# One layer of a hybrid diffusion backbone: the output projection's tiles between the second gate's units, the second norm's shift and scale at the experts' evacuation, 18 converted experts, a ring of 11

## The chip, the cores and the metric

The kernel runs on the 8 NeuronCores of one Trainium2 chip, one sample of the batch on each core; the cores exchange nothing. A core has TensorE (PE in the profile), VectorE (DVE), ScalarE (ACT), GpSimd (Pool) and SyncE (SP), which run their own instruction streams and wait for each other on semaphores, and 16 DMA engines that all queues share. The metric is the device time in microseconds of the slowest core.

## The reference, cut to what matters

Per core there are 2048 latent tokens and 256 context tokens of width 1024.

```python
# token mixing
h  = modulate(rmsnorm(x, g1), sh1, sc1)              # adaLN: sh, sc, gate are (silu(c) @ w_ada + b_ada), six blocks of 1024
b, cg, xin, q, k, v, ga, gb = split_in(h @ w_in)
ya = (b * conv3(cg * xin)) @ w_a                     # short conv, width 512
yb = window_attention(rope(q), rope(k), v, k_ctx, v_ctx, sink) @ w_b
x  = x + g1 * ((sigmoid(ga) * ya + sigmoid(gb) * yb) @ w_o)
# channel mixing
h2 = modulate(rmsnorm(x, g2), sh2, sc2)
group  = top-1 of softmax(h2 @ w_group + b_group)              # 4 groups
ids    = top-2 of the group's 8 experts (h2 @ w_router + b_router)
y      = sum over the two experts: gate * ((silu(a) * u) @ w_down[e]),  a, u = split(h2 @ w_up[e])   # 32 experts, FF 256
x  = x + g2 * y
out = rmsnorm(x, final_g)
```

`modulate(h, shift, scale)` is `h * (1 + scale) + shift`.

## The kernel before, in words

The order of every engine is the order in which the code calls its helpers. `Sched` records each operation with what it reads and writes and adds the waits; nothing is reordered. `MM` and `TR` issue matmuls and transposes (lines 320 and 328 in the profile), `ACT` an activation (313), `TT`, `TS`, `STT`, `CP`, `RCP` DVE instructions (282, 286/288, 291, 297, 300), `gdma` a DMA from Pool's queue (333), which alone can convert f32 to bf16, `sdma` one from SP's (336). All large tiles lie in one buffer `s_B`, so most rows name only that. `ps` are the 8 banks of PSUM.

The stages of a core, with their place in the profiled execution:

1. Norm, transposes and evacuation of the tokens into `HT` (bf16, channels on partitions), keys, values and queries with rotary positions (0 to 180 us). `rs_calc` makes 1/rms from a sum of squares with a DVE instruction, Sqrt on ACT and a reciprocal on DVE.
2. The C/X stage (`cx_unit`, `conv`), 16 units of 16 matmuls, then 16 of 8 matmuls for B (180 to 317 us). Between them `m2_chunk(n, bank)` computes eight blocks of 512 columns of the adaLN vectors, chunks 2 to 7 in this stage. Each needs a 2 MB f32 block of `w_ada`, loaded by `m2_load` into the one buffer `mslot`, so the next load is issued when the chunk's matmuls are done. The results are broadcast rows in `MD`: `G1b`, `B2b`, `A2b`, `G2b`. `precast(1)` converts one expert's weights from f32 to bf16, DRAM to DRAM (`w_cast`); it is called four times here.
3. Attention with the first gate's units interleaved (317 to 464 us), six more `precast` calls.
4. The second gate: 32 units of 12 matmuls, ACT Tanh, `STT` and `TT` into `mT`, with four pairs of banks; from unit 4 on eight products `wof = w_o * gate` on DVE, of `w_o` read by SP (464 to 557 us).
5. Output projection (557 to 695 us), a pipelined loop over 16 tiles of 128 tokens. `wo_mm` does 16 matmuls and adds x; `wo_sq` sums the squares; `wo_norm` multiplies by 1/rms and `A2b` on DVE and adds `B2b` on Pool, and stores the row to `h_rows`; `n2_tr` transposes the row, `n2_router` multiplies it with the router's weights. After each four tiles `route(q)` finds experts and slots in about 30 small DVE steps with a few matmuls in their midst, and Pool writes eight dispatches to `slot_list`.
6. Dispatch (695 to 762 us): SP reads the list, Pool gathers the first rows.
7. 34 experts' rounds (32 and two for overflow) of up to 256 rows: `st_T` transposes two gathered tiles into `xgT`, `st_up`, Silu, `st_down`, scatter-add to `acc_rows` (762 to 1127 us). `wload(s)` fills a ring of 9 weight buffers; experts 22 to 31 come converted, over SP, all others as f32 over Pool, where `gather` and `scatter` are queued as well.
8. Final norm and output (to 1189 us).

The loop of stage 5 and the first lines of the experts' rounds are

```python
for t in range(22):
    ...wo_mm(t); wo_norm(t - 1); wo_sq(t); n2_tr(t - 3); n2_router(t - 4); route((t - 4) // 4)
for s_ in range(4, NB):
    wload(s_)
sdma(slst, list_d ..., lkeys, ...)
```

## Time and profile before

| | us |
|---|---|
| median of three runs (1186.72, 1195.77, 1254.72) | 1195.77 |
| the profiled execution | 1190.21 |
| its span, slowest core (core 0) | 1188.7 |
| spans of the other cores | 1149.2 to 1185.5 |
| TensorE busy | 736.6 (62%) |
| DVE busy | 565.1 (48%) |
| ACT busy | 323.6 (27%) |
| Pool busy | 365.5 (31%) |
| mean granted clock of TensorE on core 0 | 0.833 |

The profile shows the slowest core. "PEclk" or "granted clock" is the share of full speed that TensorE was given. An idle time stands in brackets with what ended it. The span is 1.5 us shorter than the execution's time.

### The profile page before, as it was taken

How to read it: one execution, taken by the hardware profiler on the slowest of the kernel's cores; microseconds unless marked ns; L12 is line 12 of the kernel's file. 1: busy time of each engine (PE TensorE's matmuls, PEld its weight loads, DVE VectorE, ACT ScalarE, POOL GpSimd, SP SyncE). 2: the span in 40 equal slices, each digit the busy share in tenths (PEclk: the TensorE clock that was granted, in tenths of full speed). 3: DMA queues.
4: the chain of work that ended last, by engine and by line, in shares of the span. 5: the costliest groups of instructions: out<-in, count | busy, mean ns of one | idle time of the engine just before them, and what ended most of it. 6: DMA issues, size and time to landing. Idle time of an engine off the chain costs nothing. (4 is left out here: it accounts for less than half of the span.)

```text
span 1188.7 us, 15525 instructions; the slowest of 8 cores (1149.2 to 1188.7 us)
## 1 busy us (share of the span) xinstructions
PE 736.6 (62%) x4858; PEld 431.6 (36%) x4936; DVE 565.1 (48%) x986; ACT 323.6 (27%) x580; POOL 365.5 (31%) x322
## 2 busy tenths in 40 slices
PE   0132998775999999999666100365555766879600
PEld 0131643332455554444333100243343544557500
DVE  0133595251488888645766460042222333446534
ACT  0334322130266764223432200111111111112143
POOL 2010000000154552000465431153333444567500
PEclk9985999796999999999887655587777788889955
DMA  8799046799663545303844639689999989985469
GB/s 126 214 232 193 5 92 108 104 131 123 94 109 55 89 79 116 144 1 149 285 116 96 167 64 167 138 145 179 170 176 173 178 219 249 246 200 104 65 208 359
DMA packets 48790, 174.37 MB, mean 147 GB/s; under 512 B 14903, under 2 KB 15287, under 8 KB 42688
## 3 DMA queue, kind: packets, MB, share of 16 engines
q0 software_dynamic: 28160, 102.32, 51.8%
q1 hardware_dynamic: 20544, 71.00, 17.9%
q8 instruction: 43, 0.70, 0.3%
q14 instruction: 43, 0.35, 0.1%
HBM read 224.56 MB, written 72.91 MB: 250 GB/s over the span
## 5 line engine op out<-in xcount | busy, mean ns | idle before, releaser
L320 PE MATMUL ps<-s_B 128*128 128x512 bf16 (+3 forms) x3668 | 633.3, 334 | 22.7 <-DVE s_B L282 7.8
L320 PEld LDWEIGHTS ps<-s_B 128*128 128x128 bf16 (+1 forms) x3744 | 345.9, 101 | 300.4 <-issue 91.3
L313 ACT ACTIVATE s_B<-ps 128x512 bf16<-128x512 f32 (+3 forms) x384 | 217.5, 616 | 634.5 <-PE ps L320 362.8
L328 PE MATMUL ps<-s_identb,s_B 128*128 128x128 bf16 x816 | 78.1, 267 | 282.6 <-DMA s_B<-h_rows,s_slst 164.3
L282 DVE TENSOR_TENSOR s_B<-ps,s_B 128x512 f32<-128x512 f32 (+2 forms) x160 | 105.7, 672 | 170.0 <-PE ps L320 154.3
L328 PEld LDWEIGHTS ps<-s_identb,s_B 128*128 128x128 bf16 x816 | 67.7, 121 | 293.6 <-issue 290.4
L961 POOL DMA_INDIRECT acc_rows<-s_B,s_slst x64 | 102.9, 1608 | 58.8 <-DVE s_B L291 27.8
L291 DVE SCALAR_TENSOR_TENSOR s_B<-ps,s_slst,s_B 128x512 f32<-128x512 f32 x128 | 89.6, 746 | 39.6 <-DMA acc_rows<-s_B,s_slst 24.3
L297 DVE COPY s_B<-ps 128x1024 bf16<-128x1024 bf16 (+2 forms) x36 | 23.9, 666 | 161.6 <-PE ps L328 156.7
L282 POOL TENSOR_TENSOR s_B<-s_B,s_m 128x512 bf16<-128x512 bf16 x60 | 68.1, 1154 | 72.4 <-ACT s_B L313 72.2
L313 ACT ACTIVATE s_B<-s_B 128x1024 bf16<-128x1024 f32 (+2 forms) x58 | 54.5, 940 | 116.0 <-DMA s_B<-x 61.9
L947 POOL DMA_INDIRECT s_B<-h_rows,s_slst x64 | 66.9, 1045 | 44.4 <-DMA s_slst<-slot_list 25.0
L282 POOL TENSOR_TENSOR s_B<-s_B 128x1024 bf16<-128x1024 f32 x16 | 37.6, 2358 | 115.1 <-DVE s_stat L288 103.3
L282 DVE TENSOR_TENSOR s_B<-s_B 128x512 bf16<-128x512 bf16 (+8 forms) x124 | 59.0, 486 | 12.2 <-DMA s_B<-wo 0.6
L291 DVE SCALAR_TENSOR_TENSOR s_B<-s_B,ps 128x512 bf16<-128x512 f32 x64 | 44.0, 688 | 39.4 <-PE ps L320 38.3
L300 DVE RECIPROCAL s_dnr<-s_dnr 128x256 f32<-128x256 f32 x32 | 56.1, 1753 | 3.6 <-DVE s_dnr L282 0.5
L836 POOL DMA_INDIRECT slot_list<-s_pay,s_posi x32 | 34.6, 1080 | 57.0 <-DVE s_stat L288 33.7
L291 DVE SCALAR_TENSOR_TENSOR s_B<-s_B,s_stat 128x1024 f32<-128x1024 f32 x32 | 45.8, 1430 | 12.1 <-POOL s_B L282 6.9
L333 POOL DMA_DIRECT2D s_B<-win x8 | 4.5, 564 | 139.3 <-PE ps L320 139.0
L333 POOL DMA_DIRECT2D s_B<-wmoe x22 | 13.7, 635 | 102.7 <-PE ps L320 102.7
L333 POOL DMA_DIRECT2D s_B<-wada x12 | 6.5, 552 | 115.9 <-PE ps L320 115.9
L320 PE MATMUL ps<-s_B,s_scb 128*128 128x512 bf16 x63 | 21.6, 500 | 33.0 <-DMA s_B<-wada 32.8
...
## 6 DMA issues: line engine op xcount, KB each, us to landing
s_B<-wmoe POOLq DMA_DIRECT2D x22, 1536.0 KB, 32.7
...
w_cast<-wmoe POOLq DMA_DIRECT2D x10, 1536.0 KB, 16.8
s_B<-w_cast SPq DMA_DIRECT2D x10, 1536.0 KB, 21.2
s_B<-wada POOLq DMA_DIRECT2D x12, 1024.0 KB, 15.2
...
```

Of the source, the lines that this page charges most:

```text
L282: S.op(eng, lambda e: e.tensor_tensor(out=out, in0=a, in1=b, op=op), aps(a, b) + list(xr), [out])
L291: S.op("dve", lambda e: e.scalar_tensor_tensor(out=out, in0=a, scalar=s, in1=b, op0=op0, op1=op1), aps(a, s, b), [out])
L297: S.op(eng, lambda e: e.tensor_copy(out=out, in_=a), [a], [out])
L300: S.op("dve", lambda e: e.reciprocal(out=out, in_=a), [a], [out])
L313: S.op("act", lambda e: e.activation(out=out, in_=a, func=func, **kw), aps(a, scale, bias), aps(out, accum))
L320: ins = e.matmul(o, lhsT=l, rhs=r, start=s0, stop=s1)
L328: ins = e.transpose(o, i_, identb[:])
L333: S.op("pool", lambda e: e.dma_start(out=out, in_=in_), rd, wr, dma=key)
L836: S.op("pool", lambda e, pc=pc, pp=pp: e.indirect_dma_start(out=list_d, out_offset=bass.IndirectOffsetOnAxis(ap=pc, axis=0), in_=pp, in_of ...
L947: S.op("pool", lambda e, h=h, col=col: e.indirect_dma_start(out=xg[i][h], out_offset=None, in_=h2_d, in_offset=bass.IndirectOffsetOnAxis(a ...
L961: S.op("pool", lambda e, h=h, col=col: e.indirect_dma_start(out=acc_d, out_offset=bass.IndirectOffsetOnAxis(ap=col, axis=0), in_=yb[i][h], ...
```

## The change

- **Order of the output projection.** `gb_unit(i)` is one unit of the second gate, now with two pairs of banks. From unit 9 on the tiles of the output projection stand between the units: `wo_mm(t)` behind unit 2t + 9, `n2_tr(t)` behind unit 2t + 10, `n2_router(t)` behind unit 2t + 11, `route(0)` and `route(1)` behind units 17 and 25. Tiles 12 to 15 and the rest of the routing follow. The eight products for `wof` stand behind units 0 to 7.
- **Second norm.** `wo_mm` now also does the sum of squares, `rs_calc`, and a Copy on ACT that scales by 1/rms alone; Pool's addition and DVE's product are gone. Shift and scale of the second norm are computed as columns (`B2`, `A2`, chunks 2 to 5 of `m2_chunk` in another form). They are applied in `st_T`, by four ACT and four DVE instructions of 256 columns in place of one of each with 1024, and folded into the router's weights and bias by `router_fold`.
- **Norm statistics.** The mean is taken by the Square's scale and the epsilon is the Sqrt's bias, so that `rs_calc` has one DVE instruction less.
- **Conversions.** 18 experts in place of 10 (3 to 10, and the even ones from 12 to 30). Two are issued late in stage 2, ten in stage 3, six in stage 4. The others stay f32 loads.
- **Ring of 11** weight buffers in place of 9. Five loads are issued behind the last unit (three f32, two bf16) and six behind the last `route` (all bf16). The list is read from ACT's queue, and the Silu table is asked for behind it.

The diff, cut to its core (most of the addresses, the new inputs, names and bank columns left out):

```diff
-NPC = 10
+NPC = 18
...
-        _pc = [NE - NPC]
+        PRE = list(range(3, 11)) + list(range(12, 12 + 2 * (NPC - 8), 2))
+        _pc = [0]
...
         def rs_calc(dst, src):
-            TS(dst, src, 1.0 / D, 1e-6, ALU.mult, ALU.add)
-            ACT(dst, dst, AF.Sqrt)
+            ACT(dst, src, AF.Sqrt, bias=stat[:, 105:106])
             RCP(dst, dst)
...
         def m2_chunk(n, bk):
             w = mslot.rearrange("p (k n) -> p k n", n=512)
+            if 2 <= n < 6:
+                lst = []
+                for j in range(4):
+                    for k in range(8):
+                        lst.append((ps[bk][:, 2 * j:2 * j + 2], w[:, k, j * 128:(j + 1) * 128], scb[:, k, :], k == 0, k == 7))
+                MM(lst)
+                c0 = (n - 2) * 8
+                TT(B2[:, c0:c0 + 8], ps[bk][:, 0:8], bad2[:, c0:c0 + 8], ALU.add)
+                return
...
+        def router_fold(bk):
+
+            STT(A2[:], B2[:, 16:32], 1.0, ng2s[:], ALU.add, ALU.mult)
+            CP(B2h[:, 0:16], B2[:, 0:16])
+            TT(B2h[:, 16:32], B2[:, 0:16], B2h[:, 0:16], ALU.subtract)
+            CP(wrtr, wrtf)
+            for k in range(8):
+                TS(wrt[:, k, :], wrtf[:, k, :], A2[:, 2 * k:2 * k + 1], None, ALU.mult)
+            MM([(ps[bk][:, 0:36], B2h[:, h * 16 + 2 * k:h * 16 + 2 * k + 1].to_broadcast([128, 128]), wrtr[:, k, :], h == 0 and k == 0, h == 1 and k == 7)
+                for h in range(2) for k in range(8)])
+            TT(brtb[:], ps[bk][:, 0:36], brtb[:], ALU.add)
...
-            precast(1)
+            if j == 3:
+                precast(1)
...
-            if i % 5 == 1 and i < 28:
+            if i % 3 == 1 and i < 30:
                 precast(1)
...
-        for i in range(32):
+
+        def gb_unit(i):
             oc, c = i % 8, i // 8
-            b0 = (2 * i) % 8
+            b0 = (2 * i) % 4
...
         def wo_mm(t):
             xb = xw[t % NXS]
+            b0 = 4 if t < 12 else (0, 2, 4, 0)[t - 12]
...
             sdma(acc_d[t * 128:(t + 1) * 128, :], xb, [xb], [("acc", t)], ("acc", t % NXS))
-
-        def wo_rs1(t):
-            TS(rstd2[:, t:t + 1], ss2[:, t:t + 1], 1.0 / D, 1e-6, ALU.mult, ALU.add)
-            ACT(rstd2[:, t:t + 1], rstd2[:, t:t + 1], AF.Sqrt)
-
-        def wo_norm(t):
-            RCP(rstd2[:, t:t + 1], rstd2[:, t:t + 1])
-            STT(nt2[t % 2], xw[t % NXS], rstd2[:, t:t + 1], A2b, ALU.mult, ALU.mult)
-            TT(hrow[t % NH], nt2[t % 2], B2b, ALU.add, eng="pool")
-            sdma(h2_d[t * 128:(t + 1) * 128, :], hrow[t % NH], [hrow[t % NH]], [("h2d", t)], ("hrow", t % NH))
-
-        def wo_sq(t):
-            ACT(hrow[t % NH], xw[t % NXS], AF.Square, accum=ss2[:, t:t + 1])
+            hr = hrow[t % NH]
+            ACT(hr, xb, AF.Square, scale=RD, accum=ss2[:, t:t + 1])
+            rs_calc(rstd2[:, t:t + 1], ss2[:, t:t + 1])
+            ACT(hr, xb, AF.Copy, scale=rstd2[:, t:t + 1])
+            sdma(h2_d[t * 128:(t + 1) * 128, :], hr, [hr], [("h2d", t)], ("hrow", t % NH))
+            xw_load(t + NXS)
...
+        for i in range(32):
+            gb_unit(i)
+            if i < 8:
+                TT(wof[:, i, :], wos[:, i * 1024:(i + 1) * 1024], G1b, ALU.mult)
+            if i == 8:
+                for t in range(6, NXS):
+                    xw_load(t)
+            if i >= 10 and i % 2 == 0:
+                n2_tr((i - 10) // 2)
+            if i >= 9 and i % 2 == 1:
+                if i >= 11:
+                    n2_router((i - 11) // 2)
+                    if (i - 11) // 2 % 4 == 3:
+                        route((i - 11) // 8)
+                wo_mm((i - 9) // 2)
+            if i in (2, 7, 12, 16, 20, 24):
+                precast(1)
+        for s_ in range(5):
             wload(s_)
-        sdma(slst[:, :].rearrange("p (h e) -> p h e", h=2), list_d[0:CAP * NE, :].rearrange("(h p e) o -> p h (e o)", h=2, p=128), lkeys, [slst[:]], "lst")
+        n2_tr(11)
+        wo_mm(12)
+        n2_router(11)
+        wo_mm(13)
+        route(2)
+        n2_tr(12)
+        wo_mm(14)
+        n2_router(12)
+        n2_tr(13)
+        wo_mm(15)
+        n2_router(13)
+        n2_tr(14)
+        n2_router(14)
+        n2_tr(15)
+        n2_router(15)
+        route(3)
+        for s_ in range(5, NB):
+            wload(s_)
+        S.op("act", lambda e: e.dma_start(out=slst[:, :].rearrange("p (h e) -> p h e", h=2), in_=list_d[0:CAP * NE, :].rearrange("(h p e) o -> p h (e o)", h=2, p=128)), lkeys, [slst[:]], dma="lst")
+        ACT(stat[:, 104:105], stat[:, 104:105], AF.Silu)
...
         def st_T(s):
             i = s % 2
-            for h in range(2):
-                TR([(psb[TB[h]][:, k * 128:(k + 1) * 128], xg[s % NG][h][:, k * 128:(k + 1) * 128]) for k in range(8)])
...
+            for q in range(2):
+                TR([(psb[TB[q]][:, (k % 4) * 256 + h * 128:(k % 4) * 256 + (h + 1) * 128], xg[s % NG][h][:, k * 128:(k + 1) * 128])
+                    for k in range(4 * q, 4 * q + 4) for h in range(2)])
+                for k in range(4 * q, 4 * q + 4):
+                    src = psb[TB[q]][:, (k % 4) * 256:(k % 4 + 1) * 256]
+                    if q == 0:
+                        ACT(xgT[i][:, k, :], src, AF.Identity, scale=A2[:, 2 * k:2 * k + 1], bias=B2[:, 2 * k:2 * k + 1])
+                    else:
+                        TS(xgT[i][:, k, :], src, A2[:, 2 * k:2 * k + 1], B2[:, 2 * k:2 * k + 1], ALU.mult, ALU.add)
```

How the change moves instructions, in rows of the built programs:

Pool's queue in the C/X stage before (`wada` are the adaLN blocks, `w_cast` the conversions, `wa` the weight of the first gate's branch):

```order
L333 DMA s_B<-wada 128x4096
L333 DMA w_cast<-wmoe 384x2048
L333 DMA s_B<-wada 128x4096 x2
L333 DMA s_B<-wa 128x4096
L333 DMA w_cast<-wmoe 384x2048
L333 DMA s_B<-wada 128x4096
L333 DMA w_cast<-wmoe 384x2048
L333 DMA s_B<-wada 128x4096
L333 DMA w_cast<-wmoe 384x2048
```

and with the change:

```order
L339 DMA s_B<-wada 128x4096 x3
L339 DMA s_B<-wa 128x4096
L339 DMA s_B<-wada 128x4096 x2
L339 DMA w_cast<-wmoe 384x2048
L339 DMA s_B<-win 128x4096
L339 DMA w_cast<-wmoe 384x2048
L339 DMA s_B<-wb 128x4096
```

No conversion stands between two `wada` loads any more; the first one is behind the last of them.

DVE at the start of the second gate before (`128x512` pairs are the two instructions of a unit, `128x1024` the products for `wof`):

```order
L286 TENSOR_SCALAR s_B<-s_B 128x1024
L291 SCALAR_TENSOR_TENSOR s_B<-s_B,ps 128x512
L282 TENSOR_TENSOR s_B<-s_B 128x512
L291 SCALAR_TENSOR_TENSOR s_B<-s_B,ps 128x512
L282 TENSOR_TENSOR s_B<-s_B 128x512
L291 SCALAR_TENSOR_TENSOR s_B<-s_B,ps 128x512
L282 TENSOR_TENSOR s_B<-s_B 128x512
L291 SCALAR_TENSOR_TENSOR s_B<-s_B,ps 128x512
L282 TENSOR_TENSOR s_B<-s_B 128x512
L291 SCALAR_TENSOR_TENSOR s_B<-s_B,ps 128x512
L282 TENSOR_TENSOR s_B<-s_B 128x512
L282 TENSOR_TENSOR s_B<-s_B 128x1024
```

and with the change:

```order
L292 TENSOR_SCALAR s_B<-s_B 128x1024
L297 SCALAR_TENSOR_TENSOR s_B<-s_B,ps 128x512
L288 TENSOR_TENSOR s_B<-s_B 128x512
L288 TENSOR_TENSOR s_B<-s_B 128x1024
L297 SCALAR_TENSOR_TENSOR s_B<-s_B,ps 128x512
L288 TENSOR_TENSOR s_B<-s_B 128x512
L288 TENSOR_TENSOR s_B<-s_B 128x1024
L297 SCALAR_TENSOR_TENSOR s_B<-s_B,ps 128x512
L288 TENSOR_TENSOR s_B<-s_B 128x512
L288 TENSOR_TENSOR s_B<-s_B 128x1024
```

The first product stands behind the first unit's pair.

TensorE from the second gate into the output projection before (units and first tile in one row of 448; `s_identb` are `n2_tr`'s transposes, `s_wrt` the router's products):

```order
L320 MATMUL ps<-s_B 128x512 x448
L328 MATMUL ps<-s_identb,s_B 128x128 x8
L320 MATMUL ps<-s_B 128x512 x16
L328 MATMUL ps<-s_identb,s_B 128x128 x8
L320 MATMUL ps<-s_wrt,s_B 128x36 x8
L320 MATMUL ps<-s_B 128x512 x16
L328 MATMUL ps<-s_identb,s_B 128x128 x8
L320 MATMUL ps<-s_wrt,s_B 128x36 x8
```

and with the change, from the same place:

```order
L326 MATMUL ps<-s_B 128x512 x148
L334 MATMUL ps<-s_identb,s_B 128x128 x8
L326 MATMUL ps<-s_B 128x512 x12
L326 MATMUL ps<-s_wrt,s_B 128x36 x8
L326 MATMUL ps<-s_B 128x512 x28
L334 MATMUL ps<-s_identb,s_B 128x128 x8
L326 MATMUL ps<-s_B 128x512 x12
L326 MATMUL ps<-s_wrt,s_B 128x36 x8
L326 MATMUL ps<-s_B 128x512 x28
```

Between the transposes and the router's product of a tile stands one unit (12), between the product and the next transposes a tile and a unit (28).

ACT there, with the change (`x11` ends the Tanh of units 0 to 9; `s_B,s_stat<-s_B` is a Square, `s_stat<-s_stat` a Sqrt, `s_B<-s_B,s_stat` the scaling Copy, `128x512` a Tanh, `s_B<-ps 128x1024` the evacuation of `n2_tr`):

```order
L319 ACTIVATE s_B<-ps 128x512 x11
L319 ACTIVATE s_B,s_stat<-s_B 128x1024
L319 ACTIVATE s_stat<-s_stat 128x1
L319 ACTIVATE s_B<-s_B,s_stat 128x1024
L319 ACTIVATE s_B<-ps 128x512
L319 ACTIVATE s_B<-ps 128x1024
L319 ACTIVATE s_B<-ps 128x512
L319 ACTIVATE s_B,s_stat<-s_B 128x1024
L319 ACTIVATE s_stat<-s_stat 128x1
L319 ACTIVATE s_B<-s_B,s_stat 128x1024
```

A Sqrt stands between the Tanh of one unit and that of the next in every pair of units.

## Rows read from the trace of the kernel before

**Rows 1.** Windows by stage: us, busy us (instructions) by engine, clock, DMA share, GB/s.
```profile
197.00:300.00 103.00, 69.74 (x278) 29.35 (x283) 36.95 (x53) 18.08 (x26) 5.92 (x11) 0.83 0.91 119
...
557.00:695.00 138.00, 71.33 (x505) 38.13 (x510) 83.69 (x218) 46.69 (x78) 66.26 (x44) 0.75 0.63 177
...
804.00:938.00 134.00, 77.92 (x519) 55.22 (x530) 40.27 (x58) 15.62 (x19) 53.37 (x45) 0.74 1.02 172
```

**Rows 2.** Waits of TensorE, 100 to 330 us: total, times, longest.
```profile
PE ps L320 <- DMA s_B<-wada: 32.8, 4, 10.9
```

**Rows 3.** The tile `wada`: its loads' time to landing.
```profile
DMA to landing us min/median/max: 8.6/15.2/45.6
```

**Rows 4.** Timeline of TensorE, 95 to 330 us: start, duration, instruction, idle before.
```profile
227.19 3.57 PE L320 MATMUL ps<-s_B,s_scb 128*128 128x512 bf16 x8 [7.38 <-DMA s_B<-wada]
...
244.54 1.89 PE L320 MATMUL ps<-s_B,s_scb 128*128 128x512 bf16 x8
```

**Rows 5.** Timeline, 462 to 500 us: the first product for `wof`.
```profile
483.22 1.23 DVE L282 TENSOR_TENSOR s_B<-s_B 128x1024 bf16<-128x1024 f32 x1 [0.64 <-DMA s_B<-wo]
```

**Rows 6.** Timeline, 695 to 860 us: the dispatch.
```profile
709.46 2.77 POOL L333 DMA_DIRECT2D s_B<-wmoe  x5
...
710.87 0.38 SPq L336 DMA_DIRECT2D s_slst<-slot_list  x1
...
737.26 1.06 POOL L947 DMA_INDIRECT s_B<-h_rows,s_slst  x1 [25.03 <-DMA s_slst<-slot_list]
...
761.73 1.87 PE L328 MATMUL ps<-s_identb,s_B 128*128 128x128 bf16 x16 [66.33 <-DMA s_B<-h_rows,s_slst]
```

**Rows 7.** Timeline of TensorE, 545 to 700 us: tiles and a `route`.
```profile
592.65 0.26 PE L320 MATMUL ps<-s_B,s_umb 128*128 128x128 bf16 x1 [10.87 <-DVE s_B L294]
...
598.63 3.61 PE L320 MATMUL ps<-s_B 128*128 128x512 bf16 x16
...
611.32 1.01 PE L328 MATMUL ps<-s_identb,s_B 128*128 128x128 bf16 x8 [4.97 <-POOL s_B L282]
...
612.41 5.67 PE L320 MATMUL ps<-s_B 128*128 128x512 bf16 x16
```

**Rows 8.** Groups by line and form, whole span: busy us, mean ns, idle before.
```profile
L313 ACT ACTIVATE s_B<-s_B 128x1024 bf16<-128x1024 f32 x50 | 52.8, 1057 | 103.4 <-DMA s_B<-x 61.9 <-DVE s_stat L300 24.3 <-DVE s_B L282 9.4
L313 ACT ACTIVATE s_B<-ps 128x1024 bf16<-128x1024 bf16 x50 | 50.9, 1020 | 243.2 <-PE ps L328 226.3 <-issue 11.5 <-PE ps L320 5.4
...
L313 ACT ACT_TABLE_LOAD x12 | 15.4, 1283 | 55.6 <-DMA s_B<-acc_rows 23.9 <-DVE s_stat L288 17.3 <-DVE s_B L282 7.3
...
L313 ACT ACTIVATE s_stat<-s_stat 128x1 f32<-128x1 f32 x32 | 6.4, 201 | 9.3 <-DVE s_stat L300 5.3 <-DVE s_stat L288 4.0
...
L313 ACT ACTIVATE s_B<-ps,s_B,s_A 128x256 bf16<-128x256 bf16 x4 | 1.9, 564 | 2.3 <-PE ps L328 2.3
```

**Rows 9.** Timeline of TensorE, 940 to 1075 us: a wait and what followed.
```profile
973.24 5.17 PE L320 MATMUL ps<-s_B 128*128 128x512 bf16 x39 [0.33 <-DVE s_B L282]
...
1066.16 1.05 PE L328 MATMUL ps<-s_identb,s_B 128*128 128x128 bf16 x16 [3.30 <-DMA s_B<-h_rows,s_slst]
1067.36 6.76 PE L320 MATMUL ps<-s_B 128*128 128x512 bf16 x39
```

**Rows 10.** DMA queues, 804 to 938 us: packets, MB, share of 16 engines.
```profile
q0 software_dynamic: 5606, 23.00, 101.8%
...
s_B<-wmoe POOLq DMA_DIRECT2D x9, 1536.0 KB, 22.9
```

**Rows 11.** DMA queues, 970 to 1050 us.
```profile
q1 hardware_dynamic: 3507, 13.82, 56.5%
q0 software_dynamic: 3657, 6.35, 40.1%
```

**Rows 12.** Timeline of Pool, 860 to 1100 us: first gathers, three experts apart.
```profile
1075.18 1.07 POOL L947 DMA_INDIRECT s_B<-h_rows,s_slst  x1 [0.30 <-issue]
...
1095.19 1.07 POOL L947 DMA_INDIRECT s_B<-h_rows,s_lov  x1 [0.30 <-PE ps L320]
```

143 lines of the change are left out of this document (60 added, 83 removed).

## The prediction

> **What bounds the kernel now.** I read the stage table first. No engine is the bound of the whole: each stage has its own, and five matter here [rows 1]. In the C/X stage (197 to 300 us) TensorE is busy 69.7 of 103 us. The table of waits names the cause: 32.8 us for the four `w_ada` blocks [rows 2]. In the attention stage and the second gate's units it is TensorE itself. In the output projection (557 to 695) it works 71.3 of 138 us at a granted clock of 0.75. From 695 to 762 it does nothing: the dispatch, which has rows of its own below. In the experts' first part (804 to 938) the DMA share is 1.02 and TensorE is at 77.9 of 134; it waits for gathered rows. So waits are moved or removed here, and I follow TensorE's order through each stage. Each term is set against the profiled execution: 1188.7 us of span, 1190.2 us with what lies around it, a little under the median of 1195.8.
>
> **Conversions out of the C/X stage.** In the Pool queue a conversion of 3 MB stands between each pair of `w_ada` blocks, and the block behind it lands late. The smallest time to landing of such a block is 8.6 us [rows 3]. Without a conversion ahead, TensorE reaches chunk 3 and chunk 4 two units after the load is issued (about 6.5 us), chunk 7 four short units after (7 us), chunks 5 and 6 four full units after (13 us or more). The waits left are 2 + 1.5 + 2 = 5.5 us instead of 32.8: 27 less. After each wait the engine also ran at its lower level: eight matmuls took 3.57 us, where they took 1.89 with no wait before them [rows 4]; four times 1.7 is 7 us. The new router fold puts a short DVE chain and 16 small matmuls there, 2 us. Together **-32** (between -22, if the loads take longer than their minimum, and -36). The two conversions that stay there stand behind the last `w_ada` load. The attention stage gets ten in place of six; its TensorE order is unchanged, its DMA is half idle, so nothing. The 1 MB less of broadcast rows at the start, where the token loads wait for DMA, is worth **-3** (0 to -5).
>
> **Start of the second gate.** Before, the products for `wof` (1.23 us each) began with unit 4; the first ran as `w_o` landed, at 483.2, after a wait of only 0.6 us [rows 5]. Now the first stands behind unit 0 on DVE, and with two pairs of banks in place of four TensorE stops when it reaches unit 3, until 483.2 + 1.2 + 0.7 for the next evacuation = about 485.4. From there I count to the last matmuls of the last `route`, which ended before at 761.7 - 66.3 = 695.4 [rows 6]: 210 us.
>
> **Units and tiles interleaved.** Sixteen 128x512 matmuls take 3.61 us [rows 7], so a unit (12) takes 2.7, and a tile with its transposes and router product 4.3 (starts overlap). 29 units and 16 tiles are 78 + 69 = 147 us, plus 2 for the start at the low level. Then the waits. In a pair, tile t is followed by one unit and then by the transposes of the same tile, which need its normalised row. That chain, from the tile's last matmul: addition 0.8, Square 1.25, the table for Sqrt 1.28, Sqrt 0.2, reciprocal 0.3, Copy 1.25, handing over 0.5 = 5.6 us [rows 8]. The table is new there: Tanh stands between any two tiles, so Sqrt has to load its own each time (12 loads are in the whole trace now). The unit hides 2.7 of it; 2.9 us stay, in 11 pairs: 32. After tile 11 no unit follows, 5.6. The four `route` calls keep their place, straight ahead of their own matmuls: 10.9 each [rows 7], 44 before and now. Behind tile 15 come two rows' evacuations and the last chain, 5. An idle stretch of 3.3 us was followed by 39 matmuls in 6.76 us, and those take 5.2 where TensorE didn't idle [rows 9]; after 5.0 us sixteen took 5.67 instead of 3.61 [rows 7]. So 1.6 us for each of 11 pairs and of five other waits: 26. Sum: 147 + 2 + 32 + 6 + 44 + 5 + 26 = 262 against 210, **+52**. What is gained (a Pool addition of 2.4 us per tile, and its queueing behind dispatches, the waits of 5.0 us) is contained in that difference. Bounds: +27 with none of the 26, +75 if each chain is 2 us longer.
>
> **Dispatch.** Before, the list was read at 710.9, behind five f32 expert loads in the same engines; it landed with 737.3, and the gathers stood behind the same loads: TensorE waited 66.3 us [rows 6]. Now the three f32 loads are issued as unit 31 ends, some 80 us earlier, and the six bf16 ones when tile 15's row is stored, about 14 us before the last `route`'s matmuls. Six times 5.1 us (below) is 31, so they end 17 us after them, just as the list read is issued (710.9 - 695.4 = 15.5, unchanged: eight dispatches on Pool). The list then needs 3 us, two gathers 2.6 to issue and some 4 to land: 15.5 + 2 + 3 + 2.6 + 4 = 27. **-39** (between -44 and -12, the latter if the bf16 loads hold up list and gathers as the f32 ones did).
>
> **Experts.** Between 804 and 938 nine experts with an f32 load each used the Pool queue's DMA for 101.8% of 134 us: 14.9 us per expert [rows 10]. Between 970 and 1050 the bf16 loads took 56.5% of 80 us, 45 us for 13.8 MB or 8.8 experts, 5.1 each, and the gathers and scatters of nine 40.1%, 3.6 each: 8.8 us per expert [rows 11]. With no load an expert takes (1095.2 - 1075.2) / 3 = 6.7 us [rows 12]. Before: 13 x 14.9 + 10 x 8.8 + 2 x 10 for the overflow loads + 9 x 6.7 = 362, and from the first transposes to the last evacuation it was 362. After, with a ring of 11: 11 x 14.9 + 10 x 8.8 + 20 + 11 x 6.7 = 346, -16. The eight 256-wide evacuations of an expert take 1.9 us on ACT where one took 1.02 [rows 8]; the down projection's 1.7 us of matmuls hide most, I add 2 us. **-14** (-20 to 0). The dropped additions in the final norm: -1, since output DMA ends last.
>
> Sum: -32 - 3 + 52 - 39 - 14 - 1 = -37, from 1190.2 to **1153 us**.
>
> **The rivals.** (1) *Slower: TensorE stays at its low level through the interleaved stage.* If a wait of 3 us in every pair keeps it from rising, the 10 us of matmuls in a pair become 20: 11 x (10 - 1.6) = +92, so 1245. It decides from +3.4 us per pair beyond my sum (37 / 11). For it: the stage clock of 0.75 now, with such waits. Against: after 5.0 us of wait it was back within one tile [rows 7, 9]. 7%. (2) *A table switch costs more than its row.* The row of a load is 1.28 us and nothing idle is seen behind it; should the engine also stand empty for as long as the load takes, another 1.3 us would lie in the chains of 14 tiles, and as much before each Tanh, partly hidden: +20, 1173. 12%. The Trainium skill, "ScalarE: Activation LUTs", section "What ACT_TABLE_LOAD costs", gives a load of 1283 ns, as the trace has, and a drain of about as much again for every switch; its rule to group calls by table set speaks against this interleaving; what stands behind a load shows no such drain in this trace's rows. (3) *The list and gathers still queue*: the bf16 loads start later or run slower beside eight cores' traffic, and half of the old wait stays: +23, 1176. 13%. (4) *The wait for `w_ada` stays in part*, as two MB need more than 8.6 us when other cores convert: +14, 1167. 8%. (5) *The interleaving costs less*: TensorE doesn't fall in a 3 us wait and the row chain is shorter, +27 instead of +52: 1128. For it: an idle stretch of 3.3 us was followed by 16 transposes at full speed before the slow matmuls [rows 9]. 18%. The forecast itself: 42%.
>
> **How the numbers follow.** About 2% is what a measurement of this kernel can tell from no change; 2% below 1190.2 is 1166. Below it lie the fifth case, most of the forecast's own spread (0.37 of 0.42) and a part of the fourth and second (0.09): 0.64. Above 1214 lies the first with a little of the third: 0.09. The rest is 0.27. The range runs from 1124 (the fifth case with a little more) to 1182 (the third and second with their bounds) and leaves out the first case and some 0.1 more.
>
> **What would show it.** Right: no wait of TensorE for `w_ada` over 3 us; in the gate stage some 24 further table loads, a wait of about 3 us before the transposes of tiles 0 to 10, one of about 10 us on DVE for `w_o` near the start, and four of 11 us for `route`; 25 to 30 us between the last `route` and the first expert; 346 us for the experts. The last `route` would come about 15 us later after the span's start than now, the first expert 20 to 25 us earlier. Wrong: a granted clock of 0.6 or less in the interleaved stage, waits for gathers of over 10 us at the experts' start, or experts that still take 15 us each when the load ahead is bf16.

## The result, and the profile after

The changed kernel took 1183.63 us (median of 20 runs), the kernel before 1191.03 beside it: a ratio of 0.9945 (95% interval 0.992 to 0.997). Some executions of every kernel run slower as a whole, with a lower granted clock on one die, and all ratios here are of the others alone. The forecast was 1153 us and the range began to fail at 1182. So the change is worth half a per cent where 3% was forecast.

The profiled execution spans 1185.3 us against 1188.7. Each stage can be timed on all eight cores from five marks in the trace: the first and the last VectorE instruction on `s_dnr` (the attention stage), the cast into `s_ovn` (right behind the last route), the first transposes of gathered rows, the last addition that uses `s_lov`, and the end. Means of the eight cores, in us:

| stage | before | after | change | slowest core | forecast |
|---|---|---|---|---|---|
| up to the attention stage | 317.9 | 290.1 | -27.8 | -26.7 | -35 |
| attention | 145.6 | 145.6 | 0 | 0 | 0 |
| gate, tiles, routes | 230.6 | 294.0 | +63.4 | +65.8 | +52 |
| dispatch | 55.3 | 24.7 | -30.6 | -39.7 | -39 |
| experts | 357.5 | 354.3 | -3.2 | -8.0 | -14 |
| end | 65.4 | 68.0 | +2.6 | +5.2 | -1 |

The slowest core is core 0 before and core 4 after; its changes sum to -3.4 and the forecast's to -37. Of the 34 missing, 14 lie in the gate stage, 8 ahead of attention, 6 in the experts and 6 at the end. The stages of single cores differ by several us, so differences of a few us between two traces are read from the means.

TensorE's waits ahead of the attention stage, 100 to 330 us, answer to [rows 2] (total, times, longest):

```profile
PE ps L326 <- DMA s_B<-wada: 10.2, 3, 4.6
PE ps L326 <- DVE s_wrt L292: 3.9, 1, 3.9
```

32.8 us for `w_ada` became 10.2 (4.1 to 10.3 on the eight cores, 7.2 on the mean), and the router fold, a new short chain on VectorE, takes 3.9.

The start of the second gate on TensorE (start, duration, instruction, idle before):

```profile
445.67 2.75 PE L326 MATMUL ps<-s_B 128*128 128x512 bf16 x12 [1.60 <-DVE s_B L297]
464.18 1.86 PE L326 MATMUL ps<-s_B 128*128 128x512 bf16 x4 [15.76 <-DVE s_B L297]
483.31 24.05 PE L326 MATMUL ps<-s_B 128*128 128x512 bf16 x100 [17.27 <-DMA s_B<-win]
510.18 0.61 PE L334 MATMUL ps<-s_identb,s_B 128*128 128x128 bf16 x8 [2.83 <-ACT s_B L319]
510.62 2.75 PE L326 MATMUL ps<-s_B 128*128 128x512 bf16 x12
...
522.39 1.01 PE L334 MATMUL ps<-s_identb,s_B 128*128 128x128 bf16 x8 [2.77 <-ACT s_B L319]
523.20 3.92 PE L326 MATMUL ps<-s_B 128*128 128x512 bf16 x12
...
536.13 1.01 PE L334 MATMUL ps<-s_identb,s_B 128*128 128x128 bf16 x8 [2.77 <-ACT s_B L319]
```

The first wait, of 15.8 us, is the foreseen one: VectorE stands before `w_o` and can't evacuate unit 3. Behind it is one that was not foreseen, 17.3 us for the load of GB1, the weight of units 4 and up. The weight was issued at 435.8; the issues of 425 to 450 us (KB each, median us to landing) are:

```profile
w_cast<-wmoe POOLq DMA_DIRECT2D x4, 1536.0 KB, 92.6
s_B<-wo SPq DMA_DIRECT2D x1, 4096.0 KB, 24.6
...
s_B<-win POOLq DMA_DIRECT2D x1, 1024.0 KB, 47.3
```

GB1 took 47.3 us to land (42.6 to 48.5 on the eight cores). In the kernel before, the same two loads, issued between 440 and 475 us, took

```profile
s_B<-wo SPq DMA_DIRECT2D x1, 4096.0 KB, 18.8
...
s_B<-win POOLq DMA_DIRECT2D x1, 1024.0 KB, 15.8
```

The rows with `x8` in the timeline are the transposes of a tile: from 510 on a pair of units takes 13.7 us (522.39 to 536.13), with a wait of 2.8 us in each. After the first such wait twelve matmuls took 2.75 us as before it, after the next ones 3.9.

ScalarE's row chain in a pair:

```profile
517.92 1.06 ACT L319 ACTIVATE s_B<-s_B 128x1024 bf16<-128x1024 f32 x1 [4.58 <-DVE s_B L288]
518.89 0.19 ACT L319 ACTIVATION_READ_ACCUMULATOR s_B<-s_B 128x1 f32 x1
519.15 1.28 ACT L319 ACT_TABLE_LOAD   x1
520.44 0.29 ACT L319 ACTIVATE s_stat<-s_stat 128x1 f32<-128x1 f32 x1
521.10 1.15 ACT L319 ACTIVATE s_B<-s_B,s_stat 128x1024 bf16<-128x1024 f32 x1 [0.36 <-DVE s_stat L306]
522.26 1.28 ACT L319 ACT_TABLE_LOAD   x1
523.55 1.51 ACT L319 ACTIVATE s_B<-ps 128x512 f32<-128x512 f32 x2
```

Square, a table load, Sqrt, the reciprocal on VectorE (inside the 0.36), Copy: it is the chain that the forecast added up. Windows of 76, 25, 50 and 134 us (busy us by engine, clock, DMA share, GB/s) answer to [rows 1]:

```profile
197.00:273.00 76.00, 61.90 (x354) 27.80 (x353) 33.13 (x60) 17.49 (x25) 4.37 (x8) 0.89 0.58 94
350.00:375.00 25.00, 25.00 (x171) 12.62 (x169) 22.29 (x32) 17.54 (x40) 14.58 (x15) 1.00 0.97 117
450.00:500.00 50.00, 18.55 (x71) 7.56 (x72) 17.76 (x24) 3.58 (x6) 0.00 (x0) 0.62 1.00 187
804.00:938.00 134.00, 88.76 (x650) 61.82 (x649) 55.26 (x105) 29.74 (x59) 66.26 (x54) 0.83 0.96 206
```

In the attention stage the transfers are now full, 0.97 of all 16 engines' time. The same window of the kernel before, of which the forecast showed no row:

```profile
350.00:375.00 25.00, 24.52 (x171) 13.15 (x172) 22.22 (x34) 16.81 (x38) 13.17 (x13) 1.00 0.43 77
```

The dispatch, which answers to [rows 6]:

```profile
753.32 0.39 ACTq L932 DMA_DIRECT2D s_slst<-slot_list  x1
...
757.53 1.04 POOL L985 DMA_INDIRECT s_B<-h_rows,s_slst  x1 [8.92 <-issue]
...
761.13 1.87 PE L334 MATMUL ps<-s_identb,s_B 128*128 128x128 bf16 x16 [26.36 <-DMA s_B<-h_rows,s_slst]
```

TensorE waits 26.4 us here in place of 66.3; 27 was forecast. Core 4 is the best of the eight in this: the others wait 29.7 to 37.5 us.

### The profile page after: what moved, and what is told of

It is laid out like the page before. It is cut to its first block and busy times, and to the rows that moved or that the text cites. A ratio compares the mean times of both kernels' runs of the same rounds, so it can differ in the third digit from the quotient of the medians.

```text
span 1185.3 us, 16012 instructions; the slowest of 8 cores (1164.4 to 1185.3 us)
## 1 busy us (share of the span) xinstructions
PE 757.3 (64%) x5048; PEld 432.4 (36%) x5048; DVE 551.3 (47%) x1047; ACT 400.2 (34%) x717; POOL 324.8 (27%) x305
## 5 line engine op out<-in xcount | busy, mean ns | idle before, releaser
L326 PE MATMUL ps<-s_B 128*128 128x512 bf16 (+3 forms) x3744 | 672.7, 343 | 80.9 <-DVE s_B L294 30.7
L326 PEld LDWEIGHTS ps<-s_B 128*128 128x128 bf16 (+1 forms) x3744 | 350.5, 103 | 380.5 <-issue 176.1
L319 ACT ACTIVATE s_B<-ps 128x512 bf16<-128x512 f32 (+4 forms) x350 | 181.8, 577 | 368.0 <-PE ps L326 332.3
L334 PE MATMUL ps<-s_identb,s_B 128*128 128x128 bf16 x816 | 72.8, 259 | 213.7 <-DVE s_B L292 89.5
L334 PEld LDWEIGHTS ps<-s_identb,s_B 128*128 128x128 bf16 x816 | 63.7, 118 | 223.9 <-issue 223.4
L319 ACT ACTIVATE s_B<-ps,s_B,s_A 128x256 bf16<-128x256 bf16 (+1 forms) x156 | 78.6, 584 | 152.4 <-PE ps L334 113.6
L294 DVE TENSOR_SCALAR s_B<-ps,s_A,s_B 128x256 bf16<-128x256 bf16 (+1 forms) x156 | 55.5, 418 | 110.3 <-PE ps L334 59.7
L288 DVE TENSOR_TENSOR s_B<-s_B 128x512 bf16<-128x512 bf16 (+8 forms) x124 | 53.4, 441 | 27.3 <-DMA s_B<-wo 16.2
L306 DVE RECIPROCAL s_stat<-s_stat 128x1 f32<-128x1 f32 (+2 forms) x37 | 6.1, 166 | 118.4 <-ACT s_stat L319 112.3
L319 ACT ACT_TABLE_LOAD x30 | 38.5, 1283 | 51.6 <-DMA s_B<-acc_rows 24.9
L339 POOL DMA_DIRECT2D s_B<-wmoe x14 | 8.5, 606 | 120.0 <-PE ps L326 120.0
## 6 DMA issues: line engine op xcount, KB each, us to landing
s_B<-wmoe POOLq DMA_DIRECT2D x14, 1536.0 KB, 16.5
s_B<-wada POOLq DMA_DIRECT2D x12, 1024.0 KB, 10.4
acc_rows<-s_B SPq DMA_DIRECT2D x16, 512.0 KB, 11.1
s_B<-acc_rows SPq DMA_DIRECT2D x16, 512.0 KB, 13.7
```

The costliest lines, as they stand in the source:

```text
L288: S.op(eng, lambda e: e.tensor_tensor(out=out, in0=a, in1=b, op=op), aps(a, b) + list(xr), [out])
L294: S.op(eng, lambda e: e.tensor_scalar(out=out, in0=a, scalar1=s1, scalar2=s2, op0=op0, op1=op1), aps(a, s1, s2), [out])
L306: S.op("dve", lambda e: e.reciprocal(out=out, in_=a), [a], [out])
L319: S.op("act", lambda e: e.activation(out=out, in_=a, func=func, **kw), aps(a, scale, bias), aps(out, accum))
L326: ins = e.matmul(o, lhsT=l, rhs=r, start=s0, stop=s1)
L334: ins = e.transpose(o, i_, identb[:])
```

## Experiments

Fourteen kernels ran. What each did to the stages, in us, means of eight cores from one trace each (the first five columns), and its time against the kernel before:

| kernel | up to attention | gate to route | dispatch | experts | mean span | ratio (95% interval) |
|---|---|---|---|---|---|---|
| before | 317.9 | 230.6 | 55.3 | 357.5 | 1172.3 | |
| after | 290.1 | 294.0 | 24.7 | 354.3 | 1176.7 | 0.9945 (0.992 to 0.997) |
| 1 attention's last casts late | 288.2 | 273.8 | 32.9 | 346.1 | 1153.6 | 0.991 (0.988 to 0.995) |
| 2 gate's casts late | 288.6 | 288.0 | 32.9 | 346.0 | 1166.2 | 1.002 (0.998 to 1.007) |
| 3 transposes later | 288.9 | 256.6 | 26.4 | 345.1 | 1129.5 | 0.973 (0.964 to 0.981) |
| 4 one-piece evacuation | 287.3 | 292.3 | 22.5 | 352.6 | 1166.6 | 0.994 (0.989 to 0.999) |
| 5 before, casts moved | 288.9 | 229.4 | 55.2 | 358.9 | 1143.1 | 0.976 (0.967 to 0.985) |
| 6 start mended | 289.3 | 244.6 | 34.2 | 349.6 | 1129.5 | 0.962 (two runs) |
| 7 no interleaving | 290.3 | 293.2 | 19.2 | 346.7 | 1161.2 | 0.995 (0.991 to 0.999) |
| 8 route in slices | 288.5 | 252.7 | 31.9 | 345.6 | 1128.3 | 0.973 (0.968 to 0.978) |
| 9 casts spread | 288.1 | 249.3 | 33.9 | 347.3 | 1130.7 | 0.966 (0.956 to 0.976) |
| 10 7, mended | 288.4 | 305.7 | 17.3 | 349.8 | 1173.2 | 1.009 (1.004 to 1.013) |
| 11 before, 18 casts | 288.3 | 268.1 | 16.1 | 351.9 | 1135.6 | 0.973 (two runs) |
| 12 no gate casts | 290.9 | 235.5 | 25.8 | 387.3 | 1149.2 | 0.987 (0.980 to 0.995) |
| 13 same, in order | 289.9 | 242.3 | 16.5 | 384.0 | 1142.7 | 0.990 (0.979 to 1.000) |
| 14 x loads later | 289.0 | 247.5 | 33.8 | 349.7 | 1131.0 | 0.966 (two runs) |

For 6, 11 and 14 there is no interval: two runs of each count (1140.1 and 1141.6 us; 1152.4 and 1154.6; 1142.5 and 1146.3), set here against the median of the kernel before (1186.1, 1186.1 and 1184.6). Attention took 145.6 us in all of them. The mean span comes from one trace, the ratio from the slowest core in several runs, and the two need not agree. "Cast" is a conversion here. The expert code of 1, 2, 3, 6, 8, 9 and 14 is that of the changed kernel: their 345 to 350 us, beside 354 in its own trace, show how far one trace of this stage can be trusted.

**1 and 2: why GB1 lands late.** Of the ten conversions in the attention stage the last three were moved behind (1), or the four at the gate's start (2).

```diff
-            if i % 3 == 1 and i < 30:      # 1, attention stage
+            if i % 3 == 1 and i < 21:
-            if i in (2, 7, 12, 16, 20, 24):   # gate stage; 2: (20, 21, 22, 23, 24, 25)
+            if i in (2, 7, 12, 16, 20, 24, 26, 28, 30):
                 precast(1)
```

> The changed kernel, with the last three of the ten conversions of the attention stage (units 22, 25, 28) moved to units 26, 28 and 30 of the second gate; the four conversions at the start of the gate stay. Read from the changed kernel: the weights GB1 are issued at 435.8 us and land at 483.3, and TensorE waits 17.3 us for them at unit 4. Theory (backlog): GB1 stands in the Pool queue behind conversions that are not yet worked off. Then it lands within 20 us of its issue, the wait at unit 4 goes (the 15.8 us for w_o before unit 3 stays), and the stretch from the last attention unit to the list of counts, 290 to 300 us on the eight cores, shortens by 12 to 17 us; the time by about 15, ratio to the kernel before about 0.982. Rival (engines): w_o, the token loads and the four conversions issued within 3 us of GB1 fill the engines. Then GB1 still takes over 40 us and nothing changes.

> The changed kernel, with the four conversions that are issued in one go right behind GB1 (units 2, 7, 12 and 16 of the second gate) and the two after them moved behind the first route's dispatches (units 20 to 25); the ten of the attention stage stay. Theory (backlog in the Pool queue): they stand behind GB1, so it still lands some 45 us after its issue and the wait of 17 us at unit 4 stays; the list of counts comes at most 3 us earlier. Rival (engines): GB1 and w_o land within 20 us, TensorE's waits of 15.8 and 17.3 us shrink to 10 and less, 15 to 20 us gained there. Either way the expert loads that follow may come later, as six conversions of some 10 us each then stand ahead of the three f32 expert loads: up to 15 us more in the dispatch.

Issues of 425 to 450 us in 1, and then in 2:

```profile
s_B<-wo SPq DMA_DIRECT2D x1, 4096.0 KB, 26.2
...
s_B<-win POOLq DMA_DIRECT2D x1, 1024.0 KB, 17.5
```

```profile
s_B<-wo SPq DMA_DIRECT2D x1, 4096.0 KB, 25.2
...
s_B<-win POOLq DMA_DIRECT2D x1, 1024.0 KB, 41.4
```

In 1 the weight lands after 17.5 us (12.0 to 18.6 on the eight cores), the wait of 17 us is gone and the stage is 20.2 us shorter. In 2 it still takes 41.4 us (39.6 to 44.8) and 6.0 are gained. The backlog in Pool's queue is shown, and the rival accounts for a few us: without the conversions behind it GB1 took 4 to 5 us less, of 46 on the mean. `w_o`, on SP's queue, takes 25 to 26 us in both, on the slowest cores. The tile `w_cast` shows the backlog itself: from issue to landing a conversion of the attention stage took 11.1 to 19.0 us before (median 11.2), and 25.4 to 51.4 (median 30.7) after. The moved conversions lie ahead of the expert loads, and the dispatch took 8.2 us more in both. Little of this reaches the time: the ratio of 1 (0.991) is 0.004 below that of the change, some 4 us, though its mean span is 23 us shorter, and 2 (1.002) is no faster than the kernel before. The trace flatters it: the traced execution of 1 was the fastest of its ten, 1164.9 us at a median of 1172.8, and the kernel before took 7 us less beside it than beside the changed one.

**3: transposes one unit later.**

```diff
-            if i >= 10 and i % 2 == 0:
-                n2_tr((i - 10) // 2)
+            if i >= 12 and i % 2 == 0:
+                n2_router((i - 12) // 2)       # and route
             if i >= 9 and i % 2 == 1:
-                ... n2_router, route
+                if i >= 11:
+                    n2_tr((i - 11) // 2)
                 wo_mm((i - 9) // 2)
```

> The changed kernel, with each tile's transposes, router product and route one unit later in the interleaved stage, so that two units (5.5 us) instead of one stand between a tile's matmuls and its transposes. Theory (row chain): the wait of 2.8 us before the transposes goes in ten pairs, and with it the low level that followed it, 1.0 to 1.6 us per pair: a pair of 13.7 us becomes 9.4 to 10.5, 30 to 40 us less from the last attention unit to the list of counts, ratio to the kernel before 0.965 to 0.975. Rival: ScalarE's queue sets the pair (its Tanh, Square, table loads and copies in order), or the waits for route grow by what is gained: then under 10 us.

TensorE in one pair:

```profile
502.35 0.61 PE L334 MATMUL ps<-s_identb,s_B 128*128 128x128 bf16 x8 [0.24 <-ACT s_B L319]
502.79 6.21 PE L326 MATMUL ps<-s_B 128*128 128x512 bf16 x28
508.83 0.36 PE L326 MATMUL ps<-s_wrt,s_B 128*128 128x36 bf16 x8
509.25 2.54 PE L326 MATMUL ps<-s_B 128*128 128x512 bf16 x11
512.31 0.61 PE L334 MATMUL ps<-s_identb,s_B 128*128 128x128 bf16 x8 [0.53 <-ACT s_B L319]
512.76 6.21 PE L326 MATMUL ps<-s_B 128*128 128x512 bf16 x28
...
554.45 0.27 PE L326 MATMUL ps<-s_B,s_umb 128*128 128x128 bf16 x1 [15.08 <-DVE s_B L300]
```

A pair takes 10.0 us (502.35 to 512.31), the wait is 0.5, no matmul is slow. 37.4 us are gained, 30 to 40 were expected, although the waits for the first two routes grew, from 8.6 to 15.1 and from 8.8 to 13.6. This kernel is 2.7% faster than before (1144.35 us).

**4: evacuation in one piece.**

```diff
-                for k in range(4 * q, 4 * q + 4):    # 128x256 each
-                    ACT(..., AF.Identity, scale=A2, bias=B2)  /  TS(..., A2, B2)
+                ACT(xgT[i][:, 0:4, :], src, AF.Copy)  /  CP(xgT[i][:, 4:8, :], src)
```

> The changed kernel, with the transposed rows of an expert evacuated in two pieces of 128x1024, a Copy on ScalarE and a copy on VectorE, in place of four of 128x256 on each. This leaves out the norm's scale and shift for the experts. Experts of the changed kernel take 349 to 369 us on the eight cores, 347 to 367 before, where 14 less was predicted. Theory (evacuation): the eight pieces lie in TensorE's path, 0.9 us and more per expert (34 experts), so the experts take 340 or less: 10 to 15 us less, ratio about 0.983. Rival (transfers): where f32 loads run the DMA sets the pace, only the last eleven experts change, by 0.5 us each: 5 us less.

The experts took 352.6 us in its trace, and 345 to 354 with eight pieces. This kernel leaves out the scale and shift. The eight pieces cost nothing that can be measured, so the theory of the evacuation fell. That the transfers set the pace there fits, but a gain of the 2 us that I had added for the pieces could not be told from none.

**5: the conversions alone, on the kernel before.**

```diff
                 ws_load(1, wa_d)
-            precast(1)
+            if j == 3:
+                precast(1)
                 win_load(2, W_GA1)
+                precast(1)
-            if i % 5 == 1 and i < 28:
+            if i % 3 == 1 and i < 30:      # ends after eight, at unit 22
```

> The kernel before, with its ten conversions placed as in the changed kernel: none between the w_ada loads, two behind the last of them, eight in the attention stage (units 1 to 22). All else as before. Theory: this alone brings the attention stage 24 to 28 us earlier (it begins at 318 us on the mean of the cores before, at 290 after the whole change, of which 3 are due to the start), and since the last conversion stands some 40 us ahead of GB1, that lands within 20 us and nothing is paid back: 24 less up to the list of counts, ratio 0.98. Rival: the moved conversions come back as a wait at the second gate's start, 10 us or more, since eight of them run beside the attention stage in place of six; ratio 0.99.

TensorE's waits for `w_ada`, the window of 365 to 390 us (as above) and the issue of GB1:

```profile
PE ps L320 <- DMA s_B<-wada: 9.2, 3, 5.7
```

```profile
365.00:390.00 25.00, 24.59 (x177) 13.14 (x178) 22.11 (x34) 16.13 (x37) 13.38 (x14) 1.00 1.01 123
```

```profile
s_B<-win POOLq DMA_DIRECT2D x1, 1024.0 KB, 14.1
```

29.0 us earlier at the attention stage, nothing paid back later (229.4 against 230.6), 2.4% faster (0.967 to 0.985). So one part of the change, taken alone, gives over four times what the whole gives. The transfers are as full here as in the changed kernel, with conversions every 14 us as there. But the last one is issued at 393 us and not at 422, more than 40 us ahead of GB1, and GB1 lands in 12.9 to 14.8 us on the eight cores. Full transfers beside the attention stage cost nothing by themselves; conversions not yet done when the next weight is issued do.

**6, 8 and 14: mending the interleaved kernel.** 6 is 3 with the start mended, which means two edits together: the products for `wof` later, and the last three conversions of the attention stage moved to units 20 to 24. 8 is 6 with `route` cut into slices between units, and with the first four conversions of the gate stage held until the last product for `wof`. 14 is 6 with SP's queue reordered.

```diff
-            if i < 8:                       # 6
-                TT(wof[:, i, :], ...)
+            if 6 <= i < 10:
+                for k in (2 * i - 12, 2 * i - 11):
+                    TT(wof[:, k, :], ...)
+            ...route_g(q) with three yields, a step after each unit     # 8
-            xw_load(t + NXS)                # 14
+            if t >= 3:
+                xw_load(t - 3 + NXS)
```

> The kernel with transposes one unit later, with two more edits at the second gate's start: the last three conversions of the attention stage moved to units 20 to 22, as in the run before, and the eight products for wof moved from units 0 to 7 to units 6 to 9, two each, so that VectorE doesn't stand before w_o ahead of the evacuation of unit 3. From the last attention unit to the list of counts it took 257 us. Theory: both waits at the start go, 16 us for w_o and 13 to 17 for GB1: 224 to 230 us there, and a ratio of 0.94 to 0.95. Rival: the two waits overlap (TensorE would have stood for w_o till 463 us in any case, as tile 0 needs it at unit 9): then 235 to 240 us and a ratio of 0.955 to 0.96.

> The kernel with the start mended, with each of the first three routes cut into four slices: the steps of VectorE up to the router's ranking matmuls are put between the following units and tiles, three units ahead of those matmuls, so that TensorE does not stop for them; and the four conversions of the gate stage wait for the last product for wof, so that GB1 and w_o come first in the transfers. Theory (the wait of 13 to 15 us for each of the first two routes, 10 for the third, is only their chain of small operations): 25 to 35 us less than the kernel with the start mended from the last attention unit to the list of counts, a ratio about 0.92. Rival: VectorE's and ScalarE's own work per pair, the chain included, fills the time, so that the waits move to the units' evacuations: under 12 us less.

> The kernel with the start mended, with each load of token rows into the ring of ten issued three tiles behind the store that frees its slot instead of right behind it. Read before: SyncE's queue waits 81 to 99 us in 6 or 7 for acc_rows to land, with the next tiles' stores behind it in order. Theory (the order of SyncE's queue holds the stores of h_rows): ScalarE's waits for h_rows (33 us) shrink to under 10, the gate stage from 245 to 230 us, ratio 0.945 to 0.955. Rival (the transfers are full, so the stores land late whatever their order): 240 us and more, no change of the time.

6 gained 12.0 us in the stage, not 27 to 33: less than its rival gave. The waits at the start did shrink, to 4.0 us for GB1 and 6.2 for the products for wof ahead of tile 0, but others grew. TensorE's wait for the products and its waits for the first three routes in 6, and ScalarE's waits for stores, 425 to 720 us:

```profile
475.73 10.91 PE L326 MATMUL ps<-s_B 128*128 128x512 bf16 x40 [6.24 <-DVE s_B L288]
...
542.40 0.26 PE L326 MATMUL ps<-s_B,s_umb 128*128 128x128 bf16 x1 [18.61 <-DVE s_B L300]
...
598.19 0.26 PE L326 MATMUL ps<-s_B,s_umb 128*128 128x128 bf16 x1 [13.57 <-DVE s_B L300]
...
648.71 0.26 PE L326 MATMUL ps<-s_B,s_umb 128*128 128x128 bf16 x1 [9.80 <-DVE s_B L300]
```

```profile
ACT s_B L319 <- DMA h_rows<-s_B: 7.3, 1, 7.3
```

ScalarE can't write a row buffer before its last store has landed, and the row chain of a route's tiles stands behind that. This is worth some 6 us, and only at the first route: it waits 16.2 to 23.1 us on the eight cores of 6, 20.1 on the mean, and in 12, where ScalarE waits for no store:

```profile
536.25 0.27 PE L326 MATMUL ps<-s_B,s_umb 128*128 128x128 bf16 x1 [13.75 <-DVE s_B L300]
```

The second route waits 13.5 us in both and the third mostly 9.8. 8 took TensorE's waits for the first three routes away (2.9, 1.3 and 3.7 us are left of 18.6, 13.6 and 9.8) and got waits of 11 to 13 us for transposes and router products in their place: its rival is right. In 14 the theory fell too, as ScalarE's waits for stores did not shrink. The 33 us in its expectation, and in those of 9 and 12 below, are not those of 6: the trace of 6 has 7.3, that of 8 has 32.6. In 14 it is

```profile
ACT s_B L319 <- DMA h_rows<-s_B: 18.6, 2, 13.5
```

or, on the means of the eight cores, 15.9 us against 11.8 in 6. The median store lands in 29.6 us against 17.1, and the stage took 247.5. The order of SP's queue is not what holds the stores.

**7, 9, 10, 12 and 13: the interleaving and the conversions.** 7 is the changed kernel without interleaving, 10 the same with the mended start and spread conversions. 9 is 6 with each conversion behind a unit of its own. 7, 10 and 13 also give the tiles three pairs of banks. 12 and 13 leave the nine of the gate stage out, with and without interleaving.

```diff
         for i in range(32):
             gb_unit(i)
-            if i >= 10 and i % 2 == 0:      # 7
-                ...n2_tr, n2_router, route, wo_mm
+        for t in range(19):
+            ...wo_mm(t); n2_tr(t - 2); n2_router(t - 3); route
+            if i in (8, 11, 14, 16, 19, 21, 23, 25, 27):     # 9
+                precast(1, [mT of unit i])
```

> The changed kernel with the interleaving undone: all 32 units of the second gate, then tile by tile the output projection, with transposes two tiles behind and the router product three behind; banks, ring, row chain without Pool, conversions and loads as in the changed kernel. If the interleaving itself is what costs (two loads of ScalarE's table in each tile, the wait of 2.8 us in each pair and the low level after it), the stretch from the last attention unit to the list of counts is 255 to 265 us instead of 294: units 32 x 2.75 with 33 us of waits at the start, tiles 16 x 4.7, four routes of 10 and the end. If the interleaving hides ScalarE's row chain better than the order by tiles does, it is 290 or more. Ratio to the kernel before 0.965 to 0.975 by the first, 0.99 and more by the second.

> The kernel with the start mended, with its nine conversions of the gate stage not issued in groups of four and five but each waiting for a unit of the second gate (8, 11, 14, 16, 19, 21, 23, 25, 27), so that about one at a time is in the transfers. Read before: with four of them outstanding the transfers are busy 96 to 101% from 450 to 550 us, stores of tile rows take 33 us and more, and ScalarE waits 33 us in 3 for h_rows; the first route then waits 18.6 us. Theory (transfers hold the rows' stores): from the last attention unit to the list of counts 225 to 235 us instead of 245, the dispatch up to 5 us longer since the last conversions come later; ratio to the kernel before 0.945 to 0.96. Rival: the row chain and route by themselves set the pace: 240 us or more.

> The kernel without interleaving, with the same three mends (the last three conversions out of the attention stage, the products for wof at units 6 to 9, nine conversions each behind a unit: 6, 9, 12, ... 30). Without them it took 293 us from the last attention unit to the list of counts, of which 17.7 stood for w_o, 10.7 for GB1 and 44.8 for the store of tile 0's rows behind six conversions. Theory (those waits were the transfers', not the order's): 220 to 235 us, as good as the interleaved kernel with the same mends, so interleaving by itself earns at most 10 us. Rival: the stores still wait, as conversions run beside them: 250 us and more.

> The kernel with the start mended, with its nine conversions of the gate stage left out (nine in all: experts 3 to 10 and 12; the others are loaded in f32 as they come). Read there: transfers busy 95 to 101% from 450 to 525 us and again from 575, ScalarE's waits for the stores of h_rows 33 us in 3. Theory (conversions in the transfers cost the gate stage): from the last attention unit to the list of counts 220 to 230 us in place of 245, experts 400 us as nine more are loaded in f32 (6 us each). Rival: route and row chain alone: 240 to 245 us still.

> The same nine conversions and the same mended start, without interleaving (all units, then tiles). With nine conversions in the gate stage it took 306 us, 41 of them one wait for a store behind three conversions. Theory (the order by itself is worth little): 215 to 230 us, within 8 us of the interleaved kernel without gate-stage conversions. Rival (interleaving is worth the tens of microseconds that the runs with conversions show): 250 us or more.

TensorE's longest wait in 7, and ScalarE's waits for stores in 10:

```profile
612.04 1.01 PE L334 MATMUL ps<-s_identb,s_B 128*128 128x128 bf16 x8 [44.80 <-ACT s_B L319]
```

```profile
ACT s_B L319 <- DMA h_rows<-s_B: 91.8, 4, 41.5
```

Both first theories of 7 and 10 fell. ScalarE there waits for single stores for up to 45 us (7) and 42 us (10). A likely reason, which was argued and not tested: without interleaving units take 2.7 us each, so more conversions fall on the tiles. Spreading the conversions left the stage where it was, 249.3 against 244.6, as the rival of 9 says. Leaving them out did not: 235.5 interleaved, between theory and rival, and 242.3 in order. So what the order is worth depends on the conversions: 56 us with nine of them spread over the stage (10 against 9), 7 without (13 against 12). And the 7 need not be the order's own, since in 13 a single wait for a store of 17 to 22 us stands on every core, which no run took away. The tile `h_rows` shows what the conversions do to the stores (us to landing, minimum, median, maximum), first in 6, then in 12:

```profile
DMA to landing us min/median/max: 5.2/17.1/55.2
```

```profile
DMA to landing us min/median/max: 2.0/3.2/35.0
```

The nine conversions cost the gate stage 9 us and the dispatch 8 us, and gave the experts 38 (387.3 to 349.6), 4.2 each.

**11: eighteen conversions on the kernel before.**

```diff
-            if s >= NE - NPC:
+            if s in PRE:
+            if i in (8, 12, 16, 20, 24, 28, 30, 31):     # second gate's units
+                precast(1, [mT of unit i])
```

> The kernel before with conversions as in the changed kernel in number and pattern (eighteen, for the same experts), two behind the last w_ada load, eight in the attention stage, eight in the gate stage, each of those behind a unit (8, 12, ... 28, 30, 31); no interleaving, norm and its Pool addition as before, ring of 9. With ten conversions placed so it had a mean span of 1143 us. Theory: the shorter dispatch (55 to some 30 us on the mean of the cores) and the experts (357 to 350) come with the conversions alone, and the gate stage stays at 230 us: mean span 1110 to 1120, ratio 0.945 to 0.955. Rival: the eight conversions in the gate stage hold up x and the rows' stores there and give it back, 15 us or more.

The rival is right. Against 5, the dispatch gained 39.1 us and the experts 7.0, and the gate stage lost 38.7, with one wait of ScalarE for a store of 36.1 us. Its two runs, 1152.4 and 1154.6 us, lie within the 1149.6 to 1165.9 of the four of 5: no difference in time is shown.

## Why the prediction was wrong

**The step that failed** is the half sentence on the ten conversions of the attention stage: "its TensorE order is unchanged, its DMA is half idle, so nothing". TensorE's order was unchanged, and the stage took 145.6 us on all cores before and after. But half idle was true of six conversions (share 0.43 at 350 to 375 us), not of ten (0.97). The cost came out one stage later: GB1 stood behind a backlog and TensorE did not go on at 485.4 less the 27 us gained, but at 483.3. That is 25 us later, 22 with unit 3, which had run by then, taken off: by so much the start was mis-sized. Some 5 of it are `w_o`, which landed in 24.6 us where it had taken 18.8, and 17.3 are GB1. Runs 1, 2 and 5 show why: GB1 lands in time when the last conversions of the attention stage come later (1) or are not there (5), and not when only those behind it are moved (2). The range held no case of it.

**The rest of the gate stage** went as worked out, 8 us under its sum, and these 8 hid a part of the 22: the stage missed by 14. From unit 4 at 483.3 to the last route's matmuls at 734.3 it took 251 us, and with unit 3 254 against 262 in the sum. The wait in a pair was 2.8 us (2.9 forecast), the low level cost 1.5 per pair (1.6 forecast: twelve matmuls 3.9 instead of 2.75 us, the transposes 1.0 instead of 0.6), the routes 8.6, 8.8, 9.7 and 7.8 (10.9 each). By the runs, the 63.4 us more of this stage are: 37.4 for where the transposes stand (run 3), 12.0 for the start (6 against 3), 9.1 for conversions beside it (12 against 6), and 4.9 for all that is left (12 against before), the interleaving and the table loads among it. The parts are differences of single traces, some 3 us uncertain each (an estimate), and they hold in this order only: mending the start for GB1 alone gave 20.2 us in the changed kernel (run 1).

**Conversions out of the C/X stage**: -25 on the mean, by the difference of -27.8 and the start's share of -2.6 (the first matmul of the projections comes at 113.65 instead of 116.27, means of the cores), where -32 stood. On the mean the waits for `w_ada` fell from 30.3 to 7.2 us, so 23 and not 27 were gained there; on the slowest core 10.2 stayed where 5.5 were forecast, though the smallest time to landing is now 8.0. The median of 10.4 would have been the safer value. The router fold took 3.9, not 2. The broadcast rows' -3 was right.

**Dispatch**: right on the slowest core (-39.7), but that is luck: it took 18.0 us from the mark to the first transposes there and 21 to 29 on the other cores, so the forecast was 9 us too much on the mean. **Experts**: -14 was too much. Over the eight interleaved kernels with this code and eighteen conversions (after, 1, 2, 3, 6, 8, 9, 14) they took 348 us on the mean, 358 in before and 5, so -10. **The end** varied between 64.1 and 68.0 us among kernels with one code; the 5 us of the slowest core are not explained.

**The rivals.** (1) did not come: the granted clock in 500 to 550 us was 0.93. (2) fell: the wait of 2.8 us is that of the sum without any drain, and the rows of the chain have no gap behind a load. The Trainium skill, "ScalarE: Activation LUTs", section "What ACT_TABLE_LOAD costs", gives 1283 ns for a load, which agrees with the trace, and about as much again for a drain, for which this trace has no gap. (3), in its words, did not come in the changed kernel, but did in runs 1, 2 and 6, where conversions stood ahead of the expert loads: 8 to 10 us. (4) came to 2 us on the mean and 5 on the slowest core, of its 14. (5) did not come. The list missed the case that mattered: conversions in the transfers holding up what TensorE waits for next. What stays open is the 4.9 us of the last part, the 5 us at the end, what holds the store in 13, and whether a better placed set of eighteen conversions exists at all; none of the placements tried beat the one of run 3 by more than the intervals tell.
